# Order of two weight prefetches in a hybrid attention block: gate weights with chunks 8 to 15, casts of the second MLP weight beside the first MLP product

## The diff under test

The gate weight loads, all but the first, move from chunks 4 to 7 to chunks 8 to 11, and the casts move from chunks 8 to 15 to the steps that make the first MLP product of tiles 0 and 1, one cast beside every second output block. In chunks 4 to 7 nothing is taken from either list.

```diff
@@ -473,10 +473,8 @@
                     out.append((0.5, lambda n=n: transposes(n)))
                     if p + 2 < 16:
                         out.append((0.0, lambda n=n: x_load(n + 4)))
-            if 2 <= p < 8:
+            if 2 <= p < 4 or p >= 8:
                 out.append((0.0, lambda: emit_pref(pref, 1)))
-            elif p >= 8:
-                out.append((0.0, lambda: emit_pref(pref2, 1)))
         if p == 1:
@@ -589,7 +587,6 @@
         merge(x_steps(k - 1), yl[marks[k - 1]:(marks[k] if k < 3 else len(yl))], end=(0, 0.92, 0.95, 0.97)[k], after_y=open_next)
-    emit_pref(pref2, 100)
     limit[0] = len(PIECES)
@@ -696,7 +693,7 @@
         head = 6 if j == 1 else 0
         ps += steps[:head]
-        ps += mixed([(1.75, lambda j=j, oc=oc: FF1_out(j - 1, oc)) for oc in range(32)], steps[head:])
+        ps += mixed([(1.75, lambda j=j, oc=oc: (FF1_out(j - 1, oc), emit_pref(pref2, 1) if oc % 2 else 0)) for oc in range(32)], steps[head:])
         ps.append((0.0, lambda j=j: P.on("pool", 0, "h2_ld", j)))
```

## The program it belongs to

```python
h = rms_norm(x, ln_pre_mix)
z = h @ w_in + b_in                      # MLA latents, rope key, fox q k v, forget logits, ga, gb
o_mla = causal_attention(q_mla, k_mla, v_mla)            # 8 heads, 96 wide keys, 64 wide values
o_fox = causal_attention(q_fox, k_fox, v_fox, log_f_cum) # 8 heads, 64 wide, forget bias
merged = sigmoid(ga) * (o_mla @ w_o_mla) + sigmoid(gb) * (o_fox @ w_o_fox)
x = x + rms_norm(merged @ w_out, ln_post_mix)
h2 = rms_norm(x, ln_pre_mlp)
x = x + rms_norm(square(relu(h2 @ w_ff1)) @ w_ff2, ln_post_mlp)
```

## Where the time went without the edit

| | |
|---|---|
| median of three runs | 2088.77 us (2082.4 to 2092.0) |
| span of the profiled execution, core 6 | 2110.7 us |
| die 0, median span and granted clock | 2079.4 us, 0.980 |
| die 1, median span and granted clock | 2096.8 us, 0.969 |
| TensorE matmul busy | 1911.9 us, 91% |
| ScalarE, VectorE, GpSimd busy | 61%, 37%, 22% |
| DMA read and written over HBM | 256.60 MB, 99.29 MB: 169 GB/s |
| issues of the gate weight loads | 129.1 to 321.3 us, 16 of them |
| issues of the casts into FF2b | 377.8 to 817.0 us, 32 of them |
| first load out of FF2b | 1753.0 us |

### One profiled run, no edit

One profiled execution on the slowest core, in us unless ns is written; L12 is line 12 of the kernel. 1 busy time (PEld: TensorE's weight loads), 2 busy tenths in 40 slices (PEclk: granted clock), 3 DMA queues, 4 the chain that ended last, 5 costly groups with the idle time before them and its releaser, 6 DMA issues.

```text
span 2110.7 us, 50704 instructions; the slowest of 8 cores (2069.1 to 2110.7 us)
## 1 busy us (share of the span) xinstructions
PE 1911.9 (91%) x18290; PEld 1120.3 (53%) x18534; DVE 788.8 (37%) x1614; ACT 1290.4 (61%) x1828; POOL 469.7 (22%) x566
## 2 busy tenths in 40 slices
PE   4777887799999998989989999899999999999998
PEld 2444664366666665655555555545555554444443
DVE  5666555555455553410000011426422547110111
ACT  4444663378788877879979988864766742111221
POOL 8212210211101111010000010336434444121211
PEclk9999998999999999999999999999999999999987
DMA  7897877477955767574585435844454445464201
GB/s 159 201 212 177 187 186 167 114 171 186 201 151 141 192 161 161 143 184 146 160 206 155 130 81 140 229 145 132 131 150 129 139 129 175 153 204 135 60 1 60
DMA packets 143595, 320.99 MB, mean 152 GB/s; under 512 B 29852, under 2 KB 77879, under 8 KB 139128
## 3 DMA queue, kind: packets, MB, share of 16 engines
q1 hardware_dynamic: 115970, 221.19, 39.3%
q0 software_dynamic: 22720, 83.33, 17.0%
q10 hardware_dynamic: 4662, 13.22, 1.7%
HBM read 256.60 MB, written 99.29 MB: 169 GB/s over the span
## 4 chain that ended last, share of the span: by engine, by line
PE 72%; ACT 9%; DMA 6%; issue 5%; DVE 5%; POOL 1%; SPq 1%; ACTq 0%; DVEq 0%; POOLq 0%; another core or an unknown queue 0%
PE yb L1123 22%; PE sp L1261 17%; PE oa L1284 9%; ACT PT L1546 7%; PE sp L1333 5%; PE sp L1123 4%; PE yb L1333 3%; PE oa L1333 3%; PE yb L1307 2%; DMA KTf<-kfst_k 2%; PE oa L1123 2%; DMA KTm<-kust 1%; PE yb L1150 1%; DMA VV<-Vf 1%; DMA SG<-tg 1%
## 5 line engine op out<-in xcount | busy, mean ns | idle before, releaser
L1546 ACT ACTIVATE PT<-sp 128x1024 bf16<-128x1024 f32 x960 | 940.8, 1022 | 253.1 <-PE sp L1261 236.6
L1261 PE MATMUL sp<-QQ,KT 96*128 96x512 bf16 (+12 forms) x3328 | 641.5, 302 | 54.1 <-ACT PT L1546 32.2
L1284 PEld LDWEIGHTS oa<-VV,PT 128*128 128x128 bf16 x7680 | 358.4, 98 | 194.9 <-issue 19.5
L1284 PE MATMUL oa<-VV,PT 128*128 128x65 bf16 x7680 | 394.9, 194 | 13.2 <-DVE rd L1749 7.0
L1261 PEld LDWEIGHTS sp<-QQ,KT 96*128 96x128 bf16 (+1 forms) x3328 | 237.1, 99 | 189.1 <-issue 93.1
L1123 PE MATMUL yb<-h2T,wG 128*128 128x512 bf16 x747 | 197.1, 382 | 3.9 <-ACT tg L1528 0.7
L1927 POOL COPY hTo<-hT 128x256 bf16<-128x256 bf16 x64 | 58.1, 927 | 384.4 <-DVE hT L1407 352.5
L1749 DVE RECIPROCAL rd<-oa 128x4 f32<-128x4 f32 x64 | 11.5, 180 | 281.9 <-PE oa L1284 281.8
L1123 PE MATMUL yb<-wfv,hT 128*128 128x512 bf16 x401 | 104.3, 393 | 10.8 <-DVE qmst L1407 3.7
L1546 ACT ACTIVATE PD<-sp 128x512 bf16<-128x512 f32 (+3 forms) x256 | 93.6, 444 | 30.1 <-PE sp L1266 27.1
L1123 PE MATMUL yb<-hT,wfk 128*128 128x512 bf16 x353 | 92.3, 402 | 18.4 <-DVE kfst_k L1405 9.1
(11 more groups left out here) (355 smaller groups left out, 2578.3 us busy)
## 6 DMA issues: line engine op xcount, KB each, us to landing
xt<-xb SPq DMA_DIRECT2D x64, 512.0 KB, 7.0
VV<-Vm SPq DMA_DIRECT2D x40, 520.0 KB, 6.8
VV<-Vf SPq DMA_DIRECT2D x40, 520.0 KB, 4.7
KT<-KTm SPq DMA_DIRECT2D x80, 256.0 KB
KT<-KTf SPq DMA_DIRECT2D x80, 256.0 KB
SG<-tg ACTq DMA_DIRECT2D x24, 512.0 KB, 3.1
tg<-SG POOLq DMA_DIRECT2D x24, 512.0 KB, 4.1
KT<-KR SPq DMA_DIRECT2D x80, 128.0 KB
```

Source lines behind the costliest of these rows:

```text
L1261: i = e.matmul(SP[sp][:, off:off + N], lhsT=KT[0:dk, n % NKV, (kb % 16) * 128:(kb % 16 + 1) * 128], rhs=QQ[0:dk, u % NQ, c0:c0 + N], start ...
L1284: i = e.matmul(OA[a][:, s * 65:(s + 1) * 65], lhsT=p128, rhs=VV[:, n // 2 % NVV, vo:vo + 65], start=new, stop=(last and blocks == 1))
L1546: i = e.activation(out=dst, in_=src, func=AF.Exp, scale=float(96 ** -0.5) if pr < 4 else 0.125)
```

## Timing with the edit

The edit saved 1.5% of the run time.

The kernel after takes 2053.7 us (median of four runs, 2051.9 to 2061.2), the kernel before 2086.0 us beside it. The ratio is 0.9845, 95% interval 0.9821 to 0.9868: 32 us faster.

A forecast was written before the change was run, and what follows sets the result against it. The prediction took TensorE's waits for transfers while the gate weights load as what the change could relieve, evacuations and norms bounding the rest; 9 + 1 - 4 = 6 us to the good gave 2083 us, range 2066 to 2097 us.

The forecast's parts named there:

- the change moves DMA traffic only: Whole kernel: only DMA traffic moves, so it pays where TensorE waits for a transfer, the stretch where the gate weights load.
- About 9 us of the 32 us that TensorE is open while the gate weights load come back: 129 to 322 us: without gate loads DMA share falls to about 0.70; a quarter to a third of 32 us returns.
- One us from chunks 8 to 15: Chunks 8 to 11 swap casts for gate loads, 12 to 15 lose traffic; TensorE busy 209.6 of 218 us; 1 us gained.
- Minus 4 us where the casts go: Beside the MLP product, 1344 to 1700 us: DMA share rises to about 0.67; loads behind casts on GpSimd's queue cost 4 us.
- The strongest way to the other side: Last tile's attention: delayed GpSimd work costs 11 us, early stretch gives nothing, 2099 us; slower by over 0.5%: chance 0.11.

## Looking back

### Why the prediction was wrong

The prediction was 2083 us with a range of 2066 to 2097 us; the kernel takes 2053.7 us, ratio 0.9845 (0.9821 to 0.9868). The main cause of the gain is that moving two lists of transfers in the plan gave every engine another order of work: with the new order and the transfers issued in their old chunks the kernel took 2064.9 us (ratio 0.9888), and with the old order and the transfers issued in their new chunks it took 2087.8 us (ratio 0.9999).

The step that failed is the first one, "the change moves DMA traffic only". The diff touches DMA entries alone, but the order of all engines comes out of a rehearsal of the plan in which transfers cost wire time and GpSimd time. 570 of TensorE's 3,355 tasks stand in another place. In four kernels whose moved transfers were all issued behind other GpSimd tasks, so that order and traffic could be changed one at a time, the order gives 17 us with the transfers in their old chunks (2081.9 to 2064.9 us, the first from two runs) and 35.5 us with them in the new ones (2087.8 to 2052.3 us).

- *About 9 us of the 32 us that TensorE is open while the gate weights load come back, since the waits for evacuations and norms stay.* The share that was to come back, a quarter to a third, was a guess. The mechanism was read from two key stores in the chain of waits, and it was the wrong one for that order. With the old order and the gate loads gone, key stores in chunks 5 to 7 landed in 1.9 instead of 5.7 us and these chunks took 146.0 instead of 148.3 us. TensorE kept waiting 7.0 us for a reciprocal that stood behind two norm multiplications in VectorE's list, on every core. "Which stay" was right only of that order: in the new one these waits are gone, the key store is what holds TensorE next, and then the missing gate loads do pay, 126.8 to 120.3 us in chunks 5 to 7. TensorE's idle time in these chunks went from 19.7 to 11.5 us by the order alone, and to 8.3 us with the loads gone too. In the whole kernel the moved transfers give 12.6 us in the new order (2064.9 to 2052.3 us; some 5 us by the ratios to before) and nothing in the old.
- The store landing sooner fits the Trainium skill, "DMA: Bandwidth & Descriptors", section "Queues, rings and completion order": a DMA engine takes turns between the queues that have work for it. The trace agrees with that as far as the landing goes, 5.7 to 1.9 us with the GpSimd queue empty. That the kernel gets shorter does not follow from it, and in the old order it did not.
- *One us from chunks 8 to 15, since TensorE is busy for 96% of them.* From the end of chunk 7 to the end of chunk 15 the time went from 495.8 to 481.7 us, with four attention groups (up to 1024 score columns each) more done in it. TensorE's high share was an average over one stretch of them; chunk 8 has 13 us of gaps in 69 us, at a granted clock of 0.88. It took ten groups that chunks 5 to 7 no longer do for about 1 us.
- *Minus 4 us where the casts go, for loads on GpSimd's queue that stand behind casts.* The DMA share beside the MLP product rose from 0.45 to 0.62, by as much as forecast (0.51 to 0.67 over a longer stretch). The cost is real only in the old order: with the transfers moved and the order kept, TensorE waited 4.2 to 6.1 us on seven cores for two such loads, at a lower granted clock, and the stretch grew from 300.7 to 308.7 us, so the term was half of what it cost. Together with what that kernel gained from chunk 5 to chunk 15 (628.6 against 644.1 us, in single runs) it came to nothing, 2087.8 us. In the kernel after it cost nothing: in the new order the stretch takes 308.7 us without the casts and 307.6 us with them, and TensorE waits there for no transfer. That the stretch is 7 us longer than before comes from the order.
- *The strongest way to the other side, casts that delay GpSimd beside the last tile's attention, 2099 us.* It didn't happen: TensorE was busy for 96.4% of the stretch from the first to the last store of the squared product, and for 97.2% in before; and the early stretch did give time back.

What the order does was followed only in part. Making the old order put ten attention groups off into chunk 8, with all else as it was, gave a ratio of 0.9978 (0.9955 to 1.0001) and 5.5 of the 27 us that chunks 5 to 8 gained. The rest is finer: the reciprocal wait is one instance that the traces show, 7.0 us in three chunks on every core, 5.5 us with the groups put off and none in the new order; the others weren't taken one by one. Nor is it simply the rehearsal's charge: with the charge for these transfers taken away and the transfers left where they were the ratio was 0.9975 (0.9935 to 1.0015), with a charge near the measured engine time 1.0022 (0.9987 to 1.0057). Which of these small conflicts make chunks 9 to 12 faster in the new order stays open, and whether orders faster still exist wasn't tried.

Some of the gain is TensorE's clock. In chunk 7 the granted clock was 0.86 of the full 2.4 GHz before, where TensorE was idle for 10.9 of the 47.5 us, and 0.96 after, where it was idle for 2.6 of 42.7 us (one core). There fewer gaps and fewer slow matmuls came together, and no run parts the two.

### What to carry to other kernels

Where a model of the kernel decides the order of work, any edit to its input is an edit to all engines: compare the lists of instructions of both kernels before giving a reason for the time, and count the work between two marks before comparing stretches. To part order from traffic, let another task of the same engine carry the transfer, so that one changes and the other does not. A transfer in the chain of waits says that it ended last there, not that the time falls when it gets faster; look for what ends second, and for where TensorE has gaps that can take work from dense places. And where a change of traffic leaves the total as it was, look at its stretches before calling it worth nothing: here shorter chunks and 8 us more beside the MLP product came to nothing.

### What the runs showed that was not expected

- Taking the gate loads off the wires cut the landing of a 128 KB key store from 5.7 to 1.9 us (median of 12) and these chunks took 146.0 instead of 148.3 us in the old order, the whole kernel as long as before.
- Beside the MLP product the GpSimd queue carried 32 casts of 512 KB read and 256 KB written each on top of the rest, and the DMA share went from 0.45 to 0.62. In the new order this cost nothing (308.7 us without them, 307.6 us with them); in the old one it cost 8 us in 300, through two loads that TensorE came to wait for.
- Order and traffic don't add up: from 2081.9 us the order alone gives 17 us, the traffic alone costs 6 us, and both together give 29.6 us (2052.3 us). The first and the last figure are from two and three runs.
